# Index head sums as four 32-column products instead of one product per head

## The diff under test

The queries of the indexer are stored in another order: a stationary block is now four heads by 32 tokens, where it was one head by 128 tokens. There are as many first products as before. After Relu, a partition holds one of four heads of one of 32 tokens. The head sum is four rounds of four products: each has 32 stationary columns at its own column group (`tile_position=(0, 32 * q)`), contracts over 128 partitions (four heads x 32 tokens), and writes 32 partitions of the bank. `Dg` shrinks from 16 x 128 to 16 x 32 columns and is written by one operation instead of 16. The weights must lie by (head, token) on the partitions for that: GpSimd copies and 16 small DMAs make `WR` once, after the key stage. `Rh` has four buffers instead of three. The copy of the transposed queries into `QIT` writes the new order.

```diff
-    QIT = sb([128, 8, 1024], BF16)
+    QIT = sb([128, 2, 8, 4, 128], BF16)
...
-    Dg = [R2.sb([128, 16, 128], BF16) for _ in range(2)]
+    Dg = [R2.sb([128, 16, 32], BF16) for _ in range(2)]
+    Rh.append(R2.sb([128, 1024], BF16))
...
+            sp.wait_ge(s_wt, 1)
+            for h in range(4):
+                for q in range(4):
+                    sp.dma_start(out=WR[32 * h:32 * h + 32, q, :], in_=W2[32 * q:32 * q + 32, h, :]).then_inc(d_wr, 16)
...
+            g.wait_ge(s_kv, 17)
+            for h in range(4):
+                ins = g.tensor_copy(out=W2[:, h, :].rearrange("p (i a e) -> p i a e", i=8, a=2),
+                                    in_=WIDX[:, 0:8, :].rearrange("p i (a h e) -> p i a h e", a=2, h=4)[:, :, :, h, :])
+            ins.then_inc(s_wt, 1)
+            g.wait_ge(s_wt, 1)
+            for h in range(4):
+                g.tensor_copy(out=I4[32 * h:32 * h + 32, :], in_=ident_b[32 * h:32 * h + 32, 32 * h:32 * h + 32]).then_inc(s_pc, 1)
+                g.wait_ge(s_pc, NPC + h + 1)
...
             def diag(p):
-                g.wait_ge(s_dgm, 16 * chunk_base[p - 1])
-                for h in range(16):
-                    ins = g.tensor_scalar(out=Dg[p % 2][:, h, :], in0=ident_b, scalar1=WIDX[:, TORD[p], h:h + 1], scalar2=0.0,
-                                          op0=ALU.mult, op1=ALU.add)
-                    if h == 15:
-                        ins.then_inc(s_dg, 1)
+                if p == 3:
+                    g.wait_ge(d_wr, 256)
+                g.wait_ge(s_dgm, chunk_base[p - 1])
+                g.tensor_tensor(out=Dg[p % 2].rearrange("p (q c) t -> p q c t", q=4),
+                                in0=I4.unsqueeze(1).unsqueeze(1).to_broadcast([128, 4, 4, 32]),
+                                in1=WR[:, :, 4 * TORD[p]:4 * TORD[p] + 4].unsqueeze(3).to_broadcast([128, 4, 4, 32]),
+                                op=ALU.mult).then_inc(s_dg, 1)
...
-            def head_sum(k, col):
-                n, h = k // 16, k % 16
+            def quad_sums(n, c4, cols):
                 p, k0, ncol, has_mask = idx_chunks[n]
...
-                pe.matmul(ps[1][:, 0:ncol], lhsT=Dg[p % 2][:, h, :], rhs=col,
-                          start=h == 0, stop=h == 15 and not has_mask).then_inc(s_dgm, 1)
+                for q in range(4):
+                    ins = pe.matmul(ps[1][32 * q:32 * q + 32, 0:ncol], lhsT=Dg[p % 2][:, 4 * q + c4, :], rhs=cols[q],
+                                    start=c4 == 0, stop=c4 == 3 and not has_mask, tile_position=(0, 32 * q))
+                if c4 == 3:
+                    ins.then_inc(s_dgm, 1)
...
-                        h = it[1] % 16 + e
-                        ins = pe.matmul(dst[:, e * ncol:(e + 1) * ncol], lhsT=QIT[:, h // 2, TORD[p] * 128:(TORD[p] + 1) * 128],
-                                        rhs=KIT[:, h % 2, k0:k0 + ncol], start=True, stop=True)
+                        c4, q = (it[1] % 16 + e) // 4, (it[1] % 16 + e) % 4
+                        ins = pe.matmul(dst[:, e * ncol:(e + 1) * ncol], lhsT=QIT[:, c4 // 2, TORD[p], q, :],
+                                        rhs=KIT[:, c4 % 2, k0:k0 + ncol], start=True, stop=True)
...
-                    for e in range(it[2]):
-                        head_sum(it[1] + e, Rh[ORD[i] % 3][:, e * ncol:(e + 1) * ncol])
+                    c = it[1] % 16
+                    if it[2] == 4:
+                        quad_sums(n, c // 4, [Rh[ORD[i] % 4][:, q * ncol:(q + 1) * ncol] for q in range(4)])
+                    elif c % 4 == 2:
+                        quad_sums(n, c // 4, [Rh[(ORD[i] - 1 + q // 2) % 4][:, (q % 2) * ncol:(q % 2 + 1) * ncol] for q in range(4)])
```

More of the change, by code:

```diff
@@ L122, in build_program @@
     WIDX = sb([128, 9, 16], F32)
+    WR = WIDX[:, 0:8, :].rearrange("p i c -> p (i c)").rearrange("p (q x) -> p q x", q=4)
     eps_t = sb([128, 1], F32)
@@ L236, in build_program @@
     Q64 = R6.sb([128, 2, 8, 2, 4], BF16)
-    zs = R6.sb([128, 8], F32)
+    I4 = R6.sb([128, 32], BF16)
+    W2 = att.rearrange("p (h x) -> p h x", h=4)
     R2 = Region()
@@ L494, in build_program @@
         d_wq = [sem("d_wq%d" % j) for j in range(2)]
+        d_wr = sem("d_wr")
         s_qmm, s_qsq, s_qsd, s_qcp, s_qd, s_qst, s_qr, s_qc, s_qtr, s_qte = [
@@ L500, in build_program @@
         d_cvo = sem("d_cvo")
-        s_ap, s_dg, s_dgv, s_qk, s_rl, s_dgm, s_cm, s_isev, s_b, s_nb, s_s, s_ex, s_pv, s_ep, s_mul, s_mix, s_tt, s_te = [
+        s_ap, s_dg, s_dgv, s_qk, s_rl, s_dgm, s_cm, s_isev, s_b, s_nb, s_s, s_ex, s_pv, s_ep, s_mul, s_mix, s_tt, s_te, s_wt = [
             sem("s_" + n) for n in ("ap", "dg", "dgv", "qk", "rl", "dgm", "cm", "isev", "b", "nb", "s", "ex", "pv",
-                                    "ep", "mul", "mix", "tt", "te")]
+                                    "ep", "mul", "mix", "tt", "te", "wt")]
         s_sp, s_ix, s_sd1, s_wb, s_ttr, s_tev, s_sdb, s_sch, s_sia, s_bp, s_bm, s_bc = [
@@ L758, in _ @@
                 if p == 5:
-                    g.wait_ge(s_dgm, 16 * len(idx_chunks))
+                    g.wait_ge(s_dgm, len(idx_chunks))
                     g.wait_ge(s_nb, 2)
@@ L843, in q_transposes @@
                 ins.then_inc(s_qtr, 1)
-            def head_sum(k, col):
-                n, h = k // 16, k % 16
+            def quad_sums(n, c4, cols):
                 p, k0, ncol, has_mask = idx_chunks[n]
-                if h == 0 and n > 0:
+                if c4 == 0 and n > 0:
                     pe.wait_ge(s_isev, n)
-                if k == 16 * chunk_base[p]:
+                if c4 == 0 and n == chunk_base[p]:
                     if p <= 2:
@@ L1368, in diag @@
             def diag(p):
[L1369 to L1373, removed]
+                if p == 1:
+                    v.wait_ge(s_pc, NPC + 4)
+                    v.wait_ge(d_wr, 256)
+                v.tensor_tensor(out=Dg[p % 2].rearrange("p (q c) t -> p q c t", q=4),
+                                in0=I4.unsqueeze(1).unsqueeze(1).to_broadcast([128, 4, 4, 32]),
+                                in1=WR[:, :, 4 * TORD[p]:4 * TORD[p] + 4].unsqueeze(3).to_broadcast([128, 4, 4, 32]),
+                                op=ALU.mult).then_inc(s_dgv, 1)
             def bisect_open(p):
@@ L1628, in q_evict_T @@
                 ac.wait_ge(s_qtr, m + 1)
-                big, small = (QT, QT_s) if c < 2 else (QIT, QIT_s)
                 h0 = 4 * (c % 2)
[L1631 to L1634, removed]
+                if i < 8 and c >= 2:
+                    dst = QIT[:, c - 2, i].rearrange("p q (h t) -> p h q t", h=4)
+                    src = psb[bk][:, 0:512].rearrange("p (h q t) -> p h q t", h=4, q=4)
+                elif i < 8:
+                    dst = QT[:, h0:h0 + 4, i * 128:(i + 1) * 128]
+                    src = psb[bk][:, 0:512].rearrange("p (j t) -> p j t", j=4)
+                else:
+                    dst = (QT_s if c < 2 else QIT_s)[:, h0:h0 + 4, 0:32]
+                    src = psb[bk][:, 0:512].rearrange("p (j t) -> p j t", j=4)[:, :, 0:32]
+                ac.activation(out=dst, in_=src, func=AF.Copy).then_inc(s_qte, 1)
             def sample_act(what, j):
@@ L1666, in chunk_act @@
                 else:
-                    ac.wait_ge(s_dgm, 16 * (n + 1))
+                    ac.wait_ge(s_dgm, n + 1)
                 if p >= 6:
@@ L1683, in item_act @@
                     if ITEMS[i][0] == "heads":
-                        ac.activation(out=Rh[ORD[i] % 3], in_=PP[i % 2], func=AF.Relu)._wait_ge(s_qk, ORD[i] + 1).then_inc(s_rl, 1)
+                        ac.activation(out=Rh[ORD[i] % 4], in_=PP[i % 2], func=AF.Relu)._wait_ge(s_qk, ORD[i] + 1).then_inc(s_rl, 1)
                     else:
```

## The computation

```python
def index_scores(qi, wi, ki, q_pos, k_pos):
    dots = jnp.einsum("bthd,bld->bthl", qi, ki)            # 16 heads x 64
    s = jnp.einsum("bth,bthl->btl", wi, jax.nn.relu(dots)) # the head sum
    return jnp.where(k_pos[None, None, :] <= q_pos[None, :, None], s, -jnp.inf)
...
sc = index_scores(qib, wib, ki, tb, k_pos)
_, idx = lax.top_k(sc, topk)                               # 256
return sparse_attend(qb, take_rows(k, idx), take_rows(v, idx), idx <= tb[None, :, None])
```

## Where the time went without the edit

| what | before |
|---|---|
| median of 3 runs | 999.35 us |
| the profiled execution: time / span of its slowest core | 999.4 / 997.6 us |
| spans of the 8 cores | 989.2 to 997.6 us |
| TensorE busy / granted clock, mean | 921.7 us (92%) / 0.98 |
| VectorE busy | 559.3 us (56%) |
| ScalarE busy | 501.9 us (50%) |
| chain that ended last: PE / DVE / DMA / ACT | 62% / 24% / 5% / 4% |

### One profiled run, no edit

One profiled execution on the slowest core, in us unless ns is written; L12 is line 12 of the kernel. 1 busy time (PEld: TensorE's weight loads), 2 busy tenths in 40 slices (PEclk: granted clock), 3 DMA queues, 4 the chain that ended last, 5 costly groups with the idle time before them and its releaser, 6 DMA issues.

```text
span 997.6 us, 19311 instructions; the slowest of 8 cores (989.2 to 997.6 us)
## 1 busy us (share of the span) xinstructions
PE 921.7 (92%) x6801; PEld 539.9 (54%) x6878; DVE 559.3 (56%) x1448; ACT 501.9 (50%) x922; POOL 184.4 (18%) x340
## 2 busy tenths in 40 slices
PE   5588999999999998899999999889899999699998
PEld 2355644444576666666667656333454566344444
DVE  3487856632244365634454537999999999212221
ACT  2598745522335564663100344899988887500000
POOL 2145551100001121111220020230303012300000
PEclk9799999999999998999999999999999999989999
DMA  9979159740047765967997500500000007576664
GB/s 214 305 219 251 49 95 161 133 85 1 1 78 136 121 113 87 145 96 120 155 159 113 82 1 2 85 1 1 1 1 1 2 1 127 107 158 144 143 145 110
DMA packets 27967, 98.51 MB, mean 99 GB/s; under 512 B 6489, under 2 KB 8545, under 8 KB 22113
## 3 DMA queue, kind: packets, MB, share of 16 engines
q0 software_dynamic: 9792, 59.05, 37.2%
q1 hardware_dynamic: 18082, 38.21, 13.8%
HBM read 145.49 MB, written 10.81 MB: 157 GB/s over the span
## 4 chain that ended last, share of the span: by engine, by line
PE 62%; DVE 24%; DMA 5%; ACT 4%; issue 3%; POOL 1%; ACTq 0%; SPq 0%; DVEq 0%; POOLq 0%
PE psum L953 26%; DVE t L1396 14%; PE psum L826 12%; PE psum L1122 11%; DMA t<-w_kv 3%; PE psum L803 2%; DVE t L1401 2%; DMA t<-xall 2%; PE psum L1022 1%; DVE t L1398 1%; ACT t L1558 1%; PE psum L872 1%; PE psum L855 1%; DVE t L1380 1%; DVE t L1383 1%
## 5 line engine op out<-in xcount | busy, mean ns | idle before, releaser
L953 PE MATMUL psum<-t,t 128*128 128x384 bf16 (+1 forms) x1920 | 299.9, 313 | 0.6 <-ACT t L1725 0.5
L953 PEld LDWEIGHTS psum<-t,t 128*128 128x128 bf16 x1920 | 184.9, 98 | 94.9 <-issue 3.6
L1396 DVE TENSOR_SCALAR_CACHE_REDUCE t<-t,t 128x512 bf16<-128x512 f32 (+6 forms) x98 | 151.5, 1546 | 3.3
L1684 ACT ACTIVATE t<-psum 128x1024 bf16<-128x1024 f32 x140 | 136.9, 1030 | 27.8 <-PE psum L872 27.8
L826 PE MATMUL psum<-t,t 128*128 128x512 bf16 x562 | 129.3, 379 | 0.7
L1122 PE MATMUL psum<-t,t 128*128 128x512 bf16 x500 | 111.7, 383 | 0.9 <-issue 0.2
L872 PE MATMUL psum<-t,t 128*128 128x512 bf16 (+1 forms) x290 | 80.1, 360 | 12.3 <-ACT t L1684 7.7
L1545 DVE TENSOR_TENSOR t<-psum,t 128x512 f32<-128x512 f32 (+1 forms) x36 | 22.8, 634 | 117.2 <-PE psum L1122 113.7
L826 PEld LDWEIGHTS psum<-t,t 128*128 128x128 bf16 x576 | 54.9, 98 | 59.7
L855 PE MATMUL psum<-t,t 128*128 128x512 bf16 (+1 forms) x300 | 82.4, 362 | 2.8 <-ACT t L1670 2.5
L1686 ACT ACTIVATE t<-psum 128x1024 bf16<-128x1024 f32 x72 | 73.6, 1023 | 21.1 <-PE psum L888 21.1
(11 more groups left out here) (212 smaller groups left out, 1241.8 us busy)
## 6 DMA issues: line engine op xcount, KB each, us to landing
t<-w_f POOLq DMA_DIRECT2D x20, 1024.0 KB, 10.9
t<-xall SPq DMA_DIRECT2D x17, 1024.0 KB, 16.8
t<-w_q POOLq DMA_DIRECT2D x4, 2048.0 KB, 17.7
t<-w_out POOLq DMA_DIRECT2D x4, 2048.0 KB, 16.4
t<-xall SPq DMA_DIRECT2D x32, 256.0 KB, 4.9
y_own<-t SPq DMA_DIRECT2D x32, 256.0 KB, 3.3
t<-w_kv POOLq DMA_DIRECT2D x4, 592.0 KB, 21.6
v_own<-t SPq DMA_DIRECT2D x8, 128.0 KB, 3.5
```

The source lines that it names most:

```text
L953: ins = pe.matmul(ps[bk][:, 0:nn], lhsT=Wf[l % NF][:, kt, sub * 128:(sub + 1) * 128], rhs=xnT_own[:, kt, c0:c0 + nn], start=kt == 0, stop= ...
L1396: chain(v.tensor_scalar(out=jb[:, 0:nk], in0=IS[p][:, 0:nk], scalar1=bis[:, 6:7], scalar2=None, op0=ALU.is_ge, op1=ALU.add, accum_out=bis[ ...
L1684: ac.activation(out=Rh[ORD[i] % 3], in_=PP[i % 2], func=AF.Relu)._wait_ge(s_qk, ORD[i] + 1).then_inc(s_rl, 1)
```

## Measured

Change in run time: -0.37%.

The changed kernel took 996.73 us, the median of 7 runs, where the kernel before took 999.95 in 7. The ratio is 0.9963, with a 95% interval of 0.9948 to 0.9978: 3.7 us (2.2 to 5.2) of 999.4 are gone.

What follows compares the result with a forecast made beforehand. TensorE's unit projections were taken to bound the kernel until 625 us, VectorE's threshold searches from 628 to 854 us. Sum: 999.35 - 5.3 + 0.5, about 994.5 us, range 990.5 to 999.0.

Steps and rivals of the forecast that it cites:

- The stretch would lose 5.3 us: Between the unit projections, ahead of 628 us: 48 head-sum products get cheaper, so the search chain starts 5.3 us earlier.
- four products side by side: Head sums ahead of 628 us: 48 products take 10.3 us; four at once leave 2.6, so 7.7 us go.
- the changes of form: Around twelve groups of four head-sum products: array form changes and weight loads, guessed at 0.2 us a group, give back 2.4 us.
- The sums beside the searches, the larger part, would bring nothing: Behind 628 us: some 64 us of head sums are cut, but the searches don't wait for them; TensorE only idles longer.
- The row that it used for the head sums: Profile row giving 80.14 us of head sums, 15.57 of it in the two earlier windows, with 52 records up to 630 us.
- the figure of 64 us beside the searches: Head sums behind 628 us: 80.14 us less the 15.57 of the two earlier windows, some 64 us.
- A longer pause for the last mask would cost 0.5 us in a colder clock: At the first output products: TensorE, already waiting 4.1 us for the last mask, idles longer; may cost another 0.5 us.
- VectorE's smaller writes of the diagonals help a little: Between the units: 16 small VectorE writes that made a diagonal matrix become one, helping a little; no size given.
- The rest, small copies and GpSimd operations, would lie off the chain: Sixteen small copies and a few GpSimd operations at the start of the query stage lie off the chain, costing nothing.

## Review

### Why the prediction was right, and what in it was not

The prediction was 994.5 us, range 990.5 to 999.0, from 999.35. Measured were 996.7 us and a ratio of 0.9963 (0.9948 to 0.9978), that is 3.7 us less.

The main cause of the outcome: between the units, where TensorE is busy without a gap and sets the end, eleven rounds of four head sums take 0.43 us each where they took 0.86. The time from the first product of the index scores there to the last unit product (the stretch, below) fell from 63.96 to 59.26 us on the mean of eight cores, and 11 x 0.43 is 4.7. With the new sums in that place alone it was 59.26 as well; with the new sums everywhere but there, 63.94.

Step by step:

- *The stretch would lose 5.3 us: 7.7 from four products side by side, less 2.4 for the changes of form.* Right in both terms. It lost 4.7 us, and 0.3 more came from the twelfth round, which lies behind the last unit. Issuing every round twice made the stretch 2.38 us longer, 0.216 us for each further round of four, the price of a single product of 512 columns; so the overlap is complete. What is left of the 0.43 us, 0.215, is the fixed cost of a round. The prediction had guessed 0.2 for it with no row behind the guess; that it fits so well is luck. The Trainium skill, page "TensorEngine Tiling (Array Packing)", section "Key Properties", says that column tiles run independently and that a change of the tiling mode drains TensorE. This trace agrees: the four products start within 0.01 us of each other, with 0.09 us of gap ahead of them. The Trainium skill, page "TensorE: Matmul & The Clock Gate", section "Why this matters for your kernels", gives 2.38 times for three such tiles; here four tiles were worth 2.0 times with the fixed cost and 4.0 without it.
- *The sums beside the searches, the larger part, would bring nothing.* Right for that half alone, not quite in the whole. TensorE's busy time in that stage fell by 19 us (205.1 to 185.8), and the time from the start of the searches to the first output product went from 246.5 to 246.2 us. VectorE's bisection steps pace it; TensorE's new idle time is mostly waits for ScalarE's Relu (25 us of idle ahead of the first products in place of 12). With the new sums only beside the searches it took 246.75 us. But with the new sums only between the units it took 247.75, so once those were in place the sums beside the searches were worth some 1.6 us.
- *The row that it used for the head sums.* It was the wrong one. Line 872, named as the head sums there and in the rows shown ahead of it, is the first product of each head, which the change leaves alone (82.8 us busy after). The sums are line 855: 82.4 us, now 29.1. Both have one product of 512 columns for each head, 0.215 us each, and both lie in the same stretches, so that the sum came out the same. This was luck of the shapes, and the figure of 64 us beside the searches was that of the other line.
- *A longer pause for the last mask would cost 0.5 us in a colder clock.* It didn't. TensorE's pause grew from 4.1 to 7.1 us, but the time from the mask to the first output product stayed (20.64 and 20.59 us, mean granted clock 0.84 and 0.83), and the output projection took 122.0 and 121.7 us. The half clock (1.2 GHz) around the mask did last longer, 6.8 us in place of 3.4, but 3 to 4 us of it lay in the pause, where it slows nothing. Where less of it lay there, it did cost: with the new sums only between the units, six of eight cores had 5.3 to 5.8 us of it behind the mask, and the first output product came 21.5 us behind the mask on average.
- *VectorE's smaller writes of the diagonals help a little.* No run shows it. VectorE is busy for 33.6 us of the stretch in place of 35.0, but TensorE works there without a gap and sets its length. GpSimd's writes shrank too, from 80 that took 28.6 us to five of 5.5, and the search chain went from 225.83 to 225.3 us on most cores. With GpSimd's old writes and the old sums beside the searches it stood at 225.83 again; which of the two it was, no run set apart.
- *The rest, small copies and GpSimd operations, would lie off the chain.* This is the step that the runs don't bear out, and with it the 994.5 us. The part ahead of the stretch was 1.4 us longer on average in the changed kernel (265.0 us in both traced executions, 263.6 in the one of the kernel before), all of it behind 294.8 us, where the sixteen copies, issued from 139 to 150 us, have long landed. It spreads by 6 to 10 us between cores that do the same work, with mean granted clocks of 0.94 to 1.00 in its second third. One traced execution of the kernel before can't settle it, but five other kernels with the new weights' copies had 264.2 to 266.0 as well. The kernel with the new sums only beside the searches had spans 1.8 us longer than the kernel before in all runs, while its stages from the first head product to the first output product grew by 0.3 us only and its output projection stayed at 122.0. So 1 to 2 us seem to belong to the change. The clock does not explain them alone: with the new sums only between the units the part took 265.0 us at 0.966 in the second third, the kernel before 263.6 at 0.963. Stages add up to 4.3 us less per core; the slowest core of the trace has 3.6, and the cores of the repeated runs have 2.5.

What stays open: where those 1 to 2 us ahead of the stretch come from.

### What to carry to other kernels

A product against a diagonal uses one column of the array for each row it keeps; where the sum can be laid out so that the contraction runs over (heads x tokens) and only 32 columns come out, four such products run side by side and cost as much as one. Each visit of the narrow form among 128-column products costs a further 0.2 us, so by these numbers two visits merged into one would be worth as much as the streaming of one. Count the gain first where TensorE paces the chain: here 12 rounds of 76, made new alone, gave 3.7 of 5.3 us, and the other 64 alone gave nothing; their time turned into waits for ScalarE and VectorE.

### What the runs showed that was not expected

The stage of the searches is paced by VectorE by a narrow margin only. When the old sums were issued in bunches of four (0.86 us) in place of two after each Relu, with the same number of products, ScalarE waited for first products behind them, and the search chain grew from 225.8 to 233.0 us on all eight cores: 4.2 us in one wait for scores, and some 3 us in what the next paragraph shows.

VectorE's smallest operations stretch beside GpSimd. The step that moves the threshold is one element wide and takes 0.22 us; where a GpSimd product of two tensors had just begun, it took as long as that. The changed kernel, core 5 (start, busy, engine, line, operation, shapes):

```profile
647.43 0.22 DVE L1426 SCALAR_TENSOR_TENSOR t<-t,t 128x1 f32<-128x1 f32 x1
...
648.98 1.15 POOL L758 TENSOR_TENSOR t<-t,t 128x512 bf16<-128x512 f32 x1 [4.88 <-ACT t L1728]
649.00 0.15 DVE L1423 TENSOR_SCALAR t<-t 128x1 f32<-128x1 f32 x1
649.20 0.95 DVE L1426 SCALAR_TENSOR_TENSOR t<-t,t 128x1 f32<-128x1 f32 x1
```

It ends at 650.15, with GpSimd's product (650.13). Such meetings explain the search chains that differ with the same instructions. Counted are VectorE's operations of the chain that took over 0.06 us longer than the same operation elsewhere; a GpSimd operation ran beside every one of them:

| kernel, core | operations held | longer by, us | search chain, us |
|---|---|---|---|
| before, core 1 | 18 | 5.7 | 225.85 |
| changed, core 1 | 10 | 5.4 | 225.3 |
| changed, core 2 | 12 | 7.5 | 227.4 |
| every round twice, core 6 | 14 | 8.4 | 228.3 |
| new sums only between the units, old ones spent as before, core 4 | 24 | 8.9 | 228.8 |

In all five the chain without this excess is 219.9 to 220.1 us. So the searches spend 5 us and more on meetings with GpSimd, more than this change took off the whole time (3.7 us), and the sum moved between 5.4 and 8.9 us with the times of the other engines, between cores of one run too. No run took GpSimd's operations away from beside the searches, so what that would bring is not shown.
